# Router products inside the last cross-attention output product, DeltaNet chunk pairs as full products, squares paired on GpSimd, key norms and last fills rearranged

### What is the reference?

```python
def gated_delta_rule(q, k, v, g, beta):          # chunks of 64 tokens
    G = jnp.cumsum(g, axis=-1)
    decay = jnp.exp(jnp.where(lower_incl, G[..., :, None] - G[..., None, :], -jnp.inf))
    A = jnp.where(strict, beta[..., :, None] * jnp.einsum('bhncd,bhnsd->bhncs', k, k) * decay, 0.0)
    T_inv = lax.linalg.triangular_solve(A + eye, ...)
    u = T_inv @ (v * beta[..., None])
    w = T_inv @ (k * (beta * jnp.exp(G))[..., None])
    qk = jnp.where(lower_incl, jnp.einsum('bhncd,bhnsd->bhncs', q, k) * decay, 0.0)
    def step(S, inp):
        v_new = u_c - w_c @ S
        o = qd_c @ S + qk_c @ v_new
        S = S * last_c[..., None, None] + jnp.swapaxes(kd_c, -1, -2) @ v_new
        return S, o

def memory_cross_attention(h, m, ...):           # 4 heads of 256
    q = rms_norm((h @ w_xq).reshape(...), xq_gain)
    k = rms_norm(kv[:, :, 0], xk_gain)
    return softmax(q k^T / 16) v @ w_xo

def moe_ffn(h, w_router, b_router, w_gate_up, b_gate_up, w_down, b_down):
    logits = ht @ w_router + b_router
    top_val, top_idx = lax.top_k(logits, 4)
    combine = one_hot(top_idx) weighted by softmax(top_val)
    for e in range(32):
        gu = ht @ w_gate_up[e] + b_gate_up[e]
        act = (up + 1.0) * (gate * jax.nn.sigmoid(1.702 * gate))      # both clamped
        y = y + combine[:, e:e + 1] * (act @ w_down[e] + b_down[e])
```

### What does the change do?

- **Router.** The products of the first block's logits stand one product earlier inside the last output product (`k == 5`), and its last step `logits(0)` also inside (`k == 6`). The four bias products of the first job move from between the router's steps to behind the first rank product. `keep_warm` adds products of the identity with no use for the result. VectorE computes the negated maximum last in `choose`.
- **DeltaNet chunks.** The part of a chunk's values that doesn't depend on the state is computed for two chunks at once in full 128x128 products, as is the part of the output inside the chunks; only products with the state stay 64 high.
- **Squares.** GpSimd adds the two squared tiles of each key and query bank, and TensorE sums one tile in place of two.
- **Key norms.** The norms of key banks 2 and 3 move from before the inverse's levels to behind DeltaNet's output.
- **Last fills and stores.** The last job's four down fills all come in halves (before: two of the four), and the output is stored in four parts in place of two.
- **Gate weights.** Two small loads are issued after the root mean squares of `x` in place of before them.

```diff
@@ -226,7 +226,7 @@
         s_x = [sem(f"x_loaded{tb}") for tb in range(TB)]
         s_mem, s_gain = sem("mem_loaded"), sem("mix_gain_loaded")
         s_par, s_par2 = sem("params_loaded"), sem("gate_weights_loaded")
-        s_bias, s_half = sem("expert_biases_loaded"), sem("last_halves_landed")
+        s_bias, s_half = sem("expert_biases_loaded"), [sem(f"last_halves_landed{q}") for q in range(2)]
         s_out = sem("stored")
 
         s_ident, s_const = sem("identity_built"), sem("constants_built")
@@ -239,6 +239,8 @@
         s_gv, s_gln, s_nlf = sem("gates_in"), sem("gates_logged"), sem("gates_done")
         s_kept, s_frow, s_grow = (sem(n) for n in (
             "rows_in_memory", "fox_rows_spread", "decay_rows_spread"))
+        s_pre = sem("squares_paired")
+        s_vn, s_vd = sem("even_values_ready"), sem("even_values_copied")
         s_fmask, s_bdec = sem("fox_rows_masked"), sem("beta_decays")
         s_fs, s_fp, s_pv, s_fo = (sem(n) for n in ("fox_scores", "fox_probs", "fox_values_used", "fox_out"))
 
@@ -250,7 +252,7 @@
         s_qs = sem("query_squares_summed")
         s_xm, s_xe, s_xp = (sem(n) for n in ("xattn_max", "xattn_exp", "xattn_probs"))
 
-        s_wr, s_ga0, s_hg0 = sem("router_scaled"), sem("first_gather"), sem("first_rows_gathered")
+        s_wr, s_max, s_ga0, s_hg0 = sem("router_scaled"), sem("logit_max_negated"), sem("first_gather"), sem("first_rows_gathered")
         s_lg, s_re, s_sel, s_comb, s_flag = (sem(n) for n in (
             "logits", "router_exp", "selected", "combine_weights", "overflow_flag"))
 
@@ -313,8 +315,8 @@
         plan("vx0", 6)
         plan("vx1", 7)
         for c in range(4):
-            plan(f"vn{c}", c % 2)
             if c % 2 == 0:
+                plan(f"vn{c // 2}", c // 2)
                 plan(f"go{c // 2}", 4 + c // 2)
             if c < 3:
                 plan(f"S{c}", 2 + c % 2)
@@ -457,24 +459,26 @@
                 if half == 0:
                     sp.wait_ge(spent[s], fills_before(i, p, m))
                 sp.dma_start(slot(s).rearrange("p (k n) -> p k n", k=4)[:, 2 * half:2 * half + 2, :],
-                             dn_v[2 * pair + a, q, :, 2 * half:2 * half + 2, :]).then_inc(landed[s] if half else s_half, 16)
+                             dn_v[2 * pair + a, q, :, 2 * half:2 * half + 2, :]).then_inc(landed[s] if half else s_half[q], 16)
 
             def job(i, p, pair, last=False):
-                for m in range(JOB_FILLS - 2 if last else JOB_FILLS):
+                for m in range(JOB_FILLS - 4 if last else JOB_FILLS):
                     expert_fill(i, p, m, pair)
                 if last:
-                    for half in range(2):
-                        for m in range(JOB_FILLS - 2, JOB_FILLS):
-                            half_fill(i, p, m, pair, half)
+                    for m in (8, 10):
+                        for half in range(2):
+                            for a in range(2):
+                                half_fill(i, p, m + a, pair, half)
 
             rows_out = out[0].rearrange("(t p) d -> p t d", p=P)
 
             def store(jobs):
 
                 for n in range(2):
-                    sp.wait_ge(j_add, 4 * jobs - 2 + 2 * n)
-                    c = slice(WIDE * n, WIDE * n + WIDE)
-                    sp.dma_start(rows_out[:, :, c], xs[:, :, c]).then_inc(s_out, 16)
+                    for tb in range(TB):
+                        sp.wait_ge(j_add, 4 * jobs - 3 + 2 * n + tb)
+                        c = slice(WIDE * n, WIDE * n + WIDE)
+                        sp.dma_start(rows_out[:, tb, c], xs[:, tb, c]).then_inc(s_out, 16)
 
             def load(dst, src, s=s_par):
                 sp.dma_start(dst, src, allow_slow_non_contiguous=True).then_inc(s, 16)
@@ -554,7 +558,7 @@
                 store(ROUNDS * PAIRS)
             with sp.Else():
                 store(PAIRS)
-            sp.wait_ge(s_out, 16 * 2)
+            sp.wait_ge(s_out, 16 * 4)
 
 
         @block.gpsimd
@@ -614,8 +618,19 @@
                 pool.wait_ge(s_dec, 4 + 2 * tb)
                 pool.tensor_tensor(AT[:, tb, :, :], AT[:, tb, :, :], dec[:, tb, :, :], ALU.mult).then_inc(s_bdec, 1)
 
+            def paired(name):
+
+                pool.wait_ge(*free_of(name))
+                i = int(name[-1])
+                a = sq[:, 2 * (i % 2), :]
+                pool.tensor_tensor(a, a, sq[:, 2 * (i % 2) + 1, :], ALU.add).then_inc(s_pre, 1)
+
+            paired("kx0")
+            paired("kx1")
             for n in range(len(LEVELS)):
                 if n == 3:
+                    paired("kx2")
+                    paired("kx3")
                     pool.wait_ge(s_T0, 2)
                 for tb in range(TB):
                     if n == 0:
@@ -627,6 +642,9 @@
                     pool.tensor_tensor(ATl[n % 3][:, tb, :, :], AT[:, tb, :, :],
                                        lmask[:, n:n + 1, :].to_broadcast([P, GH, P]), ALU.mult).then_inc(s_lvl, 1)
 
+            for h in range(XH):
+                paired(f"qx{h}")
+
 
         @block.scalar
         def _(act):
@@ -634,8 +652,6 @@
                 act.dma_start(dst, src, allow_slow_non_contiguous=True).then_inc(s, 16)
 
             load(gains[:, 0, :], mix_norm[0].rearrange("(p k) -> p k", k=KD), s_gain)
-            load(wsm[:, :, 0:8], w_in_v[:, :, FF:FF + 8], s_par2)
-            load(wsm[:, :, 8:16], w_in_v[:, :, GA:GA + 8], s_par2)
 
             steps = [0]
 
@@ -675,6 +691,8 @@
 
             junk = cut(kvx, 0, TB, D)
             root_mean_squares(xs, junk, 2, [[(s_x[tb], 16)] for tb in range(TB)])
+            load(wsm[:, :, 0:8], w_in_v[:, :, FF:FF + 8], s_par2)
+            load(wsm[:, :, 8:16], w_in_v[:, :, GA:GA + 8], s_par2)
             for i, g in enumerate((mem_norm, xattn_norm)):
                 load(gains[:, 1 + i, :], g[0].rearrange("(p k) -> p k", k=KD), s_par)
             load(gains[:, 3, :].rearrange("p (q k) -> p q k", k=2), moe_norm[0].rearrange("(q p k) -> p q k", p=P, k=2), s_par)
@@ -852,7 +870,7 @@
                 b = bank_of(act, f"lk{tb}")
                 read(act.activation(lks[:, tb, :], b[:, 0:P], ACT.Copy), f"lk{tb}")
             for tb in range(TB):
-                act.wait_ge(s_lg, tb + 1)
+                act.wait_ge(s_max, tb + 1)
                 act.activation(rt[:, tb, 3, :], lg[:, tb, :], ACT.Exp, bias=rcol[:, tb, 3:4]).then_inc(s_re, 1)
 
 
@@ -1078,7 +1096,7 @@
                 V.tensor_tensor(TiT[:, tb, :, :], idb, ATl[0][:, tb, :, :], ALU.subtract).then_inc(s_T0, 1)
                 b = bank_of(dve, f"X0_{tb}")[:, :].rearrange("p (h c) -> p h c", h=GH)
                 read(V.tensor_tensor(Ti[:, tb, :, :], idb, b, ALU.subtract), f"X0_{tb}")
-            for i in range(4):
+            for i in range(2):
                 key_norms(i)
             for n in range(1, len(LEVELS)):
                 for tb in range(TB):
@@ -1096,8 +1114,13 @@
 
             for c in range(4):
                 tb, r0 = c // 2, CHUNK * (c % 2)
-                b = bank_of(dve, f"vn{c}")
-                read(V.tensor_copy(vnew[r0:r0 + CHUNK, tb, :], b[r0:r0 + CHUNK, :]), f"vn{c}")
+                if c % 2:
+                    b = bank_of(dve, f"vn{tb}")
+                    read(V.tensor_copy(vnew[r0:r0 + CHUNK, tb, :], b[r0:r0 + CHUNK, :]), f"vn{tb}")
+                else:
+                    dve.wait_ge(s_vn, tb + 1)
+                    b = ps[turn[f"vn{tb}"][0]]
+                    V.tensor_copy(vnew[r0:r0 + CHUNK, tb, :], b[r0:r0 + CHUNK, :]).then_inc(s_vd, 1)
                 if c < 3:
                     b = bank_of(dve, f"S{c}")[:, :].rearrange("p (h d) -> p h d", h=GH)
                     if c:
@@ -1106,7 +1129,7 @@
                         link(V.tensor_tensor(Sd, St, expG[:, tb, :, r0 + CHUNK - 1:r0 + CHUNK].to_broadcast([P, GH, GD]),
                                              ALU.mult))
 
-                        dve.wait_ge(*(full_of(f"go{tb}") if c % 2 else (s_os, c // 2 + 1)))
+                        dve.wait_ge(*(full_of(f"go{tb}") if c % 2 else (s_os, c // 2)))
                         read(V.tensor_tensor(St, Sd, b, ALU.add), f"S{c}")
                     else:
                         read(V.tensor_copy(St, b), f"S{c}")
@@ -1126,6 +1149,9 @@
                 read(V.tensor_scalar(mixT[:, 4:8, P * tb:P * tb + P], b, gout_gain[:, 0:1], None, ALU.mult), f"gT{tb}")
                 dve.wait_ge(*free_of(f"gT{tb}"))
 
+            for i in range(2, 4):
+                key_norms(i)
+
             def residual(name, banks=range(4)):
 
                 for i in banks:
@@ -1179,16 +1205,16 @@
                 read(V.scalar_tensor_tensor(L, b[:, 0:NE], rs[:, 4 + tb:5 + tb], brt[:, :], ALU.mult, ALU.add), f"lg{tb}")
                 dve.wait_ge(*free_of(f"lg{tb}"))
                 link(V.max(top8[:, tb, :], L))
-                link(V.tensor_scalar(rcol[:, tb, 3:4], top8[:, tb, 0:1], -1.0, None, ALU.mult))
-                V.tensor_scalar(rt[:, tb, 0, :], L, top8[:, tb, TOPK - 1:TOPK], None, ALU.is_gt).then_inc(s_lg, 1)
```

(99 more changed lines are left out.)

### Where does the old version spend its time?

How to read it: one execution, slowest core, us unless ns; L and a number is a source line. 1 busy time by engine, 2 the same in 40 slices (tenths; PEclk the granted TensorE clock), 3 DMA queues, 4 the chain that set the end, 5 groups by cost and what they waited for, 6 DMA issues and landing times.

```text
span 1306.6 us, 14092 instructions
## 1 busy us (share of the span) xinstructions
PE 1229.7 (94%) x5788; PEld 598.7 (46%) x5788; DVE 346.7 (27%) x673; ACT 157.8 (12%) x295; POOL 35.9 (3%) x65
## 2 busy tenths in 40 slices
PE   8999989999989999999989889999989889999988
PEld 7687887458543443333424233343424333333423
DVE  2747762221133121131202113031202113031202
ACT  3353221012220010000001000000001000000001
POOL 4100220000000000000000000000000000000000
PEclk9999999999979999999999999999999999999999
DMA  8634410280939999999999999999999999999996
GB/s 255 221 129 128 131 65 1 65 313 21 385 130 409 427 428 427 427 429 427 429 428 428 429 427 429 429 427 429 428 429 428 428 429 429 428 427 427 428 425 257
DMA packets 56325, 445.39 MB, mean 341 GB/s; under 512 B 12408, under 2 KB 12440, under 8 KB 31320
## 3 DMA queue, kind: packets, MB, share of 16 engines
q1 hardware_dynamic: 53240, 444.69, 82.4%
q10 hardware_dynamic: 3040, 0.08, 0.1%
HBM read 443.69 MB, written 1.07 MB: 340 GB/s over the span
## 4 chain that ended last, share of the span: by engine, by line
PE 65%; DMA 32%; DVE 2%; issue 1%; ACT 1%; SPq 0%; DVEq 0%; ACTq 0%
DMA ring<-in_w_down_dram 21%; PE ps L1954 17%; PE ps L1907 13%; DMA early<-in_w_down_dram 10%; PE ps L1382 9%; PE ps L1852 4%; PE ps L1389 4%; PE ps L1615 2%; PE ps L1666 2%; PE ps L1806 2%; PE ps L1470 1%; DMA ring<-in_w_in_dram 1%; PE ps L1859 1%; PE ps L1923 1%; PE ps L1580 1%
## 5 line engine op out<-in xcount | busy, mean ns | idle before, releaser
L1907 PE MATMUL ps<-ring,work 128*64 128x512 f32 x1376 | 348.9, 605 | 27.8 <-DMA ring<-in_w_gate_up_dram 17.1
L1907 PEld LDWEIGHTS ps<-ring,work 128*64 128x64 f32 x1376 | 111.6, 139 | 232.8 <-issue 222.6
L1954 PE MATMUL ps<-ring,work 128*64 128x512 f32 x688 | 194.4, 596 | 6.4 <-DMA early<-in_w_down_dram 3.2
L1300 DVE TENSOR_TENSOR xs<-xs,ps 128x512 f32<-128x512 f32 x64 | 44.0, 688 | 403.0 <-PE ps L1859 403.0
L1907 PE MATMUL ps<-early,work 128*64 128x512 f32 x256 | 118.0, 616 | 4.6 <-DMA kvx<-in_w_gate_up_dram 4.5
L1907 PE MATMUL ps<-kvx,work 128*64 128x512 f32 x256 | 113.2, 595 | 0.0
L1954 PEld LDWEIGHTS ps<-ring,work 128*64 128x64 f32 x688 | 57.5, 137 | 94.9 <-issue 79.0
L863 ACT ACTIVATE work<-work 128x512 f32<-128x512 f32 x32 | 20.2, 630 | 576.5 <-DVE work L1312 576.5
L1382 PE MATMUL ps<-rowsT,ring 128*128 128x256 f32 x384 | 84.4, 380 | 3.7 <-DMA ring<-in_w_in_dram 2.1
L1954 PE MATMUL ps<-rowsT,work 128*64 128x512 f32 x176 | 79.1, 597 | 3.5 <-DMA ring<-in_w_down_dram 3.5
L1907 PE MATMUL ps<-rowsT,work 128*64 128x512 f32 x160 | 72.4, 606 | 10.5 <-DMA ring<-in_w_gate_up_dram 10.5
(11 more groups left out here) (303 smaller groups left out, 1133.5 us busy)
## 6 DMA issues: line engine op xcount, KB each, us to landing
ring<-in_w_gate_up_dram SPq DMA_DIRECT2D x86, 2048.0 KB, 31.1
ring<-in_w_down_dram SPq DMA_DIRECT2D x41, 2048.0 KB, 31.8
early<-in_w_gate_up_dram SPq DMA_DIRECT2D x16, 2048.0 KB, 33.2
kvx<-in_w_gate_up_dram SPq DMA_DIRECT2D x16, 2048.0 KB, 30.0
rowsT<-in_w_down_dram SPq DMA_DIRECT2D x11, 2048.0 KB, 31.8
rowsT<-in_w_gate_up_dram SPq DMA_DIRECT2D x10, 2048.0 KB, 31.6
ring<-in_w_in_dram SPq DMA_DIRECT2D x7, 2048.0 KB, 11.0
early<-in_w_down_dram SPq DMA_DIRECT2D x5, 2048.0 KB, 31.8
```

Source lines behind the costliest of these rows:

```text
L1300: V.tensor_tensor(dst, dst, ps[banks[tb]][:, :], ALU.add).then_inc(j_add, 1)
L1907: ins = M.matmul(ps[b][r, :], hgT[:, k, r], w[a][:, kk, WIDE * b:WIDE * b + WIDE], start=False, stop=(k == KD - 1))
L1954: ins = M.matmul(ps[4 + b][r, :], actT[:, k, r], w[a][:, kk, WIDE * b:WIDE * b + WIDE], start=False, stop=(k == KF - 1))
```

### What were the times without the change?

| | before |
|---|---|
| median of 3 runs | 1309.07 us (1308.97 to 1309.57) |
| profiled execution: time, span | 1308.35 us, 1306.6 us |
| TensorE products busy, share | 1229.7 us, 94% |
| VectorE, ScalarE, GpSimd busy | 346.7, 157.8, 35.9 us |
| chain of waits: TensorE, DMA, VectorE | 65%, 32%, 2% |
| bytes moved, mean rate over the span | 445.39 MB, 341 GB/s |
| mean granted TensorE clock | 0.986 |
| last wait of TensorE for an expert fill | 0.80 us, ends at 1284.24 us |
| last product starts, last residual addition starts | 1298.95 us (group of 8), 1302.69 us |

### Faster or slower?

Run time went down by 1.6%.

| | before | after |
|---|---|---|
| median, four runs each | 1309.32 us | 1287.05 us (1286.86 to 1289.52) |
| ratio after to before, 95% interval | | 0.9838 (0.9824 to 0.9851) |
| profiled execution: time, span | 1308.35, 1306.6 us | 1286.87, 1285.1 us |
| TensorE products busy | 1229.7 us | 1215.1 us |
| mean granted TensorE clock | 0.986 | 0.991 |

The kernel is 22.3 us faster by the medians and 21.5 us by the two profiled spans.

What follows compares the result with a forecast made beforehand. TensorE was taken to bound everything up to the first expert job, and weight transfers everything after it. The terms summed to 19.1 us saved, giving 1290 us, between 1285 and 1296, with chance 0.96 for faster by over 0.2%.

Steps and rivals of the forecast that it cites:

- one for one: Before the first freed slots at 391.79 us: TensorE time saved reaches the end in full; later savings do not, except in the tail.
- Key norms, said 4 us: At the inverse: half of the norms move behind it, into a VectorE gap, ending TensorE's 2.93 us wait; 4 us off.
- the block's 3.45 us: At the inverse: the time TensorE's block takes after its 2.93 us wait for VectorE at 183.70 us.
- DeltaNet, said 6 us: In the chunks: sixteen value passes go, 40 of 56 output passes remain, none slowly alternating; 1.7 and 4.5 us, 6 together.
- Squares, said 1.7 us: At key and query sums: fewer TensorE products, but GpSimd's addition stands before a late bank in each group; 1.7 us.
- half of TensorE's 3.4 us: At the squares: dropping one of two products per bank for eight banks saves TensorE about 3.4 us; 1.7 us was counted.
- Router, said 6 us: Before the first expert job: earlier logits and choice, bias products off the path, filler possibly holding the clock; 6 us.
- the wait for the last choice: In the router: TensorE's wait that ends at 378.71 us should end 5 us sooner.
- The prediction's half: At the gather at 380.99 us, 3.75 us long: filler may hold the higher clock level; half of 1.9 us counted.
- Gate weights, said 0.2 us: At the start of the kernel: issuing the gate-weight load late saves 0.2 us.
- Tail, said 1.2 us: At the last job's end: 0.8 us of wait and half of the last store go, 1.2 us.
- The way to the other side: GpSimd's additions ahead of its masks and split last fills outweigh all savings: 1312 us; slower had chance 0.02.

### Why the prediction came close, and which terms it mis-sized

**The main cause.** The expert weights stream without a gap from the moment the first job frees its first slots, and that moment is set by TensorE's work in front of it. The changed kernel reaches it at 371.74 us in place of 391.79 us, and 20.0 of the 21.5 us between the profiled spans are this. The prediction said that what is saved before this moment would reach the end one for one; the stretch from there to the last job's last gate-up products lasted 882.66 us before and 882.77 us after, and between 882.3 and 883.3 us in six kernels that each had one part of the change undone or altered. The step holds.

**Key norms, said 4 us.** The prediction took off VectorE's norms that stood before the inverse's levels. The lead grew by 4.28 us there: 3.1 us because the second block of the inverse starts without a wait for VectorE, and 1.2 us because the products behind that wait had run at a granted clock of 0.54 (183.7 to 187.0 us) and now run at 1.00. With the norms alone put back a wait of 2.33 us for VectorE returned, the clock fell behind it again (0.78 and 0.76), and the stage ended 4.20 us later, 1.7 us of it by slower products (kernel 1292.88 us). The term is right. The prediction read the block's 3.45 us into its 4 us without saying that its length was the clock.

**DeltaNet, said 6 us.** The prediction took 1.7 us off for the values (16 fewer passes) and 4.5 us for the outputs (16 fewer, and none in the slow alternation of two products). By the two timelines the values gave 1.8 us (6.69 to 4.92 us) and the outputs 4.5 us (9.67 to 5.14 us), so both steps hold. The stretch gave 6.68 us in all: the prediction rounded its two down to 6, and 0.4 us lie in the groups beside them. With the old walk alone put back the kernel took 1294.52 us. With the old products and only their order changed, four against the state and then four inside the chunk, the walk lost 2.57 of its 34.84 us. So 2.6 us of the gain come from the order, and the other 4.0 us go with 32 passes less, 0.126 us each. The alternation costs where the products differ in rows (128 against 64), 0.14 us for each change, and not where both are 128 by 64: sixteen such passes in alternation take 1.90 us. The Trainium skill, "TensorEngine Tiling (Array Packing)", Key Properties, says that changing the tiling mode, not just the tile, drains TensorE. These runs agree in that a change of rows costs time, and give its size here; that TensorE drains is not seen in them.

**Squares, said 1.7 us.** The prediction set a gain on TensorE against an addition on GpSimd in front of a late bank. Measured: 0.87 us gained on key banks 0 and 1, 0.47 us lost on banks 2 and 3, where TensorE now waits 1.84 us for GpSimd's addition, and 1.43 us gained on the queries: 1.83 us. The sum came out nearly right. That half of TensorE's 3.4 us would be lost to GpSimd was a guess and not worked out, so this is in part luck. It wasn't tried alone; it rests on the two timelines.

**Router, said 6 us: two halves mis-sized, in opposite directions.** The prediction gave 5 us to the wait for the last choice and 1 us, half of 1.9 us, to the clock. The lead at the last rank product grew by 4.5 us (378.71 less 360.76, less the 13.44 us of lead before it), and the stretch behind it by 2.1 us. With the router's old order put back and no filler, the profiled execution lost 6.6 us again (median 1295.73 us).

Of the 4.5 us, about 2.1 us come from the first choice. It was to end before the residual addition is due, and nearly does: the addition starts 0.30 us after the end of the last output product, where it had started 2.36 us after it. The bias products, once on the path, held the router's next two steps back by 1.1 and 1.5 us, in part because they ran at the lower clock level. These are readings of the two timelines; the parts were not tried apart.

The 2.1 us came because the granted clock stayed at 1.00, the 2.4 GHz level, all through. Before, it fell to 0.50, the 1.2 GHz level, after a stretch in which TensorE was busy 0.95 of 2.5 us, and the gather (eight products in sixteen passes, which the prediction called sixteen products) took 3.75 us in place of 2.02. With the five filler products alone taken out it fell as well (gather 3.76 us, kernel 1288.86 us). But the filler doesn't always hold it. The clock fell in this stage in all three profiled executions without filler (the kernel before, the one with the router's old order, the one with the filler alone taken out), and in two of the five with it (the changed kernel and four with another part undone or altered), at a cost of 1.6 us. The filler itself delays the last rank product by 0.6 us. The prediction's half stood for a chance: in the execution compared here the whole came. How often it comes isn't known from so few. The Trainium skill, "TensorE: Matmul & The Clock Gate", What's actually happening, says that "the default state is throttled, and activity releases the throttle"; the three falls without filler agree, and the two falls with it show that adding these products is not always enough.

**Gate weights, said 0.2 us.** The lead at the first projection was 0.65 us. But in six more profiled executions with the late loads the first memory-weight fill was issued between 105.06 and 105.61 us, mean 105.27, where the changed kernel had 104.82 and the kernel before 105.47. The means differ by 0.2 us, and the one execution of the kernel before lies inside the range of the others, so a gain isn't shown; of the 0.65 us most is scatter.

**Tail, said 1.2 us.** 0.76 us at the down products and 0.8 us at the stores, 1.45 us net of the small loss in the stream. With both put back the kernel took 1288.90 us, which is 1.3 us more by the trace, the start left out.

**The sum.** 19.1 us was predicted and 21.5 us came, by spans. The difference of 2.4 us: DeltaNet 0.7, router 0.6, the start 0.45, norms 0.3, tail 0.25, squares 0.1. All terms erred to the same side, and the 0.45 us of the start are scatter. By the medians the gain is 22.3 us.

**The way to the other side.** GpSimd's additions and the split fills were to hold TensorE and the stream back. The additions did so once, with the 1.84 us wait above, for 0.47 us net; the split fills held nothing.

**What stays open.** By the medians, the parts put back one by one cost more than by the traces (router 9.5 against 6.6 us, chunk walk 8.3 against 6.8, norms 6.7 against 5.8, filler and tail 2.7 each against 1.85 and 1.3; each measured against the kernel before in its own runs). The kernel before itself was 0.9 us lower in those runs, which explains a good part; clock falls in executions without a trace may be the rest, and weren't seen. In the changed kernel the one longer time, 1289.52 us, had a mean clock of 0.987, and the other three, 1286.86 to 1287.23 us, had 0.991 or 0.992.

### What carries over to other kernels?

Find the moment from which transfers run without a gap, and count what is saved before it in full and what is saved behind it as nothing, except at the very end, behind the last transfer. Within a row of small TensorE products, group those of one shape: here 2.6 of the 6.6 us gained in DeltaNet's chunks came from the order alone. Where TensorE waits in short steps for other engines ahead of dense work, a few idle products may hold its clock, but measure how often they do.

### What did the runs show of the hardware?

- A change between products of 128 and of 64 rows costs 0.14 us each time (2.57 us over 18 changes). Alternating between two products of the same shape shows no such cost: sixteen passes take 1.90 us, and sixteen grouped ones of the two different shapes 2.03 us.
- Four bias products of 32 rows, each on its own 32 rows, take 1.14 us behind one another (eight passes), and one alone takes 1.12 us (two passes), both at a granted clock of 1.00.
- Behind a wait of TensorE of 2.93 us the granted clock was 0.54 for 3.3 us, and the products there took 1.2 us more than at 1.00; behind one of 2.33 us it was 0.78 and 0.76 for 7.4 us, and they took 1.7 us more.
- Whether the granted clock falls in the same code differs from one execution to the next: with the same filler it stayed at 1.00 in three profiled executions and fell in two. TensorE had been busy 0.52 of 1.8 us before one of the falls, and 0.41 of 1.7 us in the changed kernel at the same place, where the clock stayed.
- A store of 256 KB lands 2.0 us after its issue and one of 512 KB 2.8 us after, and splitting the last stores took 0.8 us off the end.
